# Second output projection of a two-block transformer: the first tile's products split by half of the contraction, and the copies that feed them

## The diff under test

TensorE transposes the convolution's half of both tiles, then opens the first tile's two units one after the other with the products of chunks 4 to 7, in two PSUM banks at once. The transposes of the attention's half stand between these two units. The products of chunks 0 to 3 then close the first unit, and then the second. The second tile is computed as before. The copies are divided by half and no longer by bank: ScalarE copies the convolution's half of both tiles, VectorE the attention's half.

```diff
--- before.py
+++ after.py
@@ -889,13 +889,33 @@
                 mm = pe.matmul(ps[:, 7, 144:216], cc(C_ONE), wrs[:, c * 72:(c + 1) * 72], start=c == 0, stop=c == DC - 1)
             mm.then_inc(wsum_done, 1)
 
-            for half, bank in ((1, 2), (0, 5)):
-                for i in range(TI):
-                    pe.wait_ge(xn_done, 5 + 2 * (1 - half) + i)
-                    for c in range(4):
-                        mm = pe.transpose(ps[:, bank + i, c * P:(c + 1) * P],
-                                          xn3[:, i, (4 * half + c) * P:(4 * half + c + 1) * P], IDN)
-                    mm.then_inc(xt_done, 1)
+            def mixed_features(half, i):
+
+                pe.wait_ge(xn_done, 5 + 2 * (1 - half) + i)
+                for c in range(4):
+                    mm = pe.transpose(ps[:, (5, 2)[half] + i, c * P:(c + 1) * P],
+                                      xn3[:, i, (4 * half + c) * P:(4 * half + c + 1) * P], IDN)
+                mm.then_inc(xt_done, 1)
+
+            for i in range(TI):
+                mixed_features(1, i)
+            pe.wait_ge(hta_done, 5)
+            banks = [unit_bank() for n in range(2)]
+            for n in range(2):
+                chunk_in(WO2 + n)
+                for c in range(4, DC):
+                    pe.matmul(ps[:, banks[n], :], hT3[:, c, 0:P], cview(WO2 + n)[:, c, :], start=c == 4, stop=False,
+                              skip_group_check=True)
+                if n == 0:
+                    for i in range(TI):
+                        mixed_features(0, i)
+            pe.wait_ge(htv_done, 5)
+            for n in range(2):
+                for c in range(4):
+                    mm = pe.matmul(ps[:, banks[n], :], hT3[:, c, 0:P], cview(WO2 + n)[:, c, :], start=False, stop=c == 3,
+                                   skip_group_check=True)
+                mm.then_inc(unit_done[banks[n]], 1)
+
             def x_features(i, n):
 
 
@@ -915,29 +935,21 @@
                                    wrs[:, c * 72:(c + 1) * 72], start=c == 0, stop=c == DC - 1, skip_group_check=True)
                 return mm
 
-            for i in range(TI):
-                pe.wait_ge(hta_done, 5 + i)
-                pe.wait_ge(htv_done, 5 + i)
-                for n in range(2):
-                    if i == 0:
-                        chunk_in(WO2 + n)
-                    if i == 0:
-                        token_unit(hT3, i, cview(WO2 + n), DC)
-                        continue
-                    x_features(0, n)
-                    if n == 0:
-                        token_unit(hT3, i, cview(WO2 + n), DC)
-                        continue
-                    b = unit_bank()
-                    for c in range(DC):
-                        if c == 4:
-                            pe.wait_ge(ld_wr, 16)
-                            logits(0, 0, 1, 0)
-                            logits(0, 1, 2, 0).then_inc(r_lg, 1)
-                            x_features(1, 0)
-                        mm = pe.matmul(ps[:, b, :], hT3[:, c, P:T], cview(WO2 + n)[:, c, :], start=c == 0,
-                                       stop=c == DC - 1, skip_group_check=True)
-                    mm.then_inc(unit_done[b], 1)
+            pe.wait_ge(hta_done, 6)
+            pe.wait_ge(htv_done, 6)
+            x_features(0, 0)
+            token_unit(hT3, 1, cview(WO2), DC)
+            x_features(0, 1)
+            b = unit_bank()
+            for c in range(DC):
+                if c == 4:
+                    pe.wait_ge(ld_wr, 16)
+                    logits(0, 0, 1, 0)
+                    logits(0, 1, 2, 0).then_inc(r_lg, 1)
+                    x_features(1, 0)
+                mm = pe.matmul(ps[:, b, :], hT3[:, c, P:T], cview(WO2 + 1)[:, c, :], start=c == 0,
+                               stop=c == DC - 1, skip_group_check=True)
+            mm.then_inc(unit_done[b], 1)
             logits(1, 0, 3, 0)
             x_features(1, 1)
             logits(1, 1, 4, 1).then_inc(r_lg, 1)
@@ -1337,7 +1349,11 @@
                 act.activation(hT[:, i * W5:(i + 1) * W5], ps[:, 5 + i, :], ACT.Square,
                                scale=HD ** -0.5).then_inc(sq_ok, 1)
             for i in range(TI):
-                to_hT((colB[:, 72:80], None), i, 7 + i, (5, 6))
+                act.wait_ge(xt_done, 5 + i)
+                for c in range(4, DC):
+                    ins = act.activation(hT3[:, c, i * P:(i + 1) * P], ps[:, 2 + i, (c - 4) * P:(c - 3) * P], ACT.Copy,
+                                         scale=colB[:, 72 + c:73 + c])
+                ins.then_inc(hta_done, 1)
             def x_columns(i, n, c1=4):
                 act.wait_ge(xt_done, 9 + 2 * i + n)
                 act.copy(hT3[:, 4 * n:4 * n + c1, i * P:(i + 1) * P],
@@ -1776,7 +1792,11 @@
                     src = dst if half else ps[:, 5 + i, :].rearrange("p (h d) -> p h d", d=HD)
                     dve.tensor_tensor(dst, src, bc(r[:, i * H:(i + 1) * H], HD), ALU.mult).then_inc(xn_done, 1)
             for i in range(TI):
-                to_hT((colB[:, 72:80], None), i, 5 + i, (2, 3))
+                dve.wait_ge(xt_done, 7 + i)
+                for c in range(4):
+                    ins = dve.tensor_scalar(hT3[:, c, i * P:(i + 1) * P], ps[:, 5 + i, c * P:(c + 1) * P],
+                                            colB[:, 72 + c:73 + c], None, ALU.mult)
+                ins.then_inc(htv_done, 1)
             L3 = rL.rearrange("p (i n) -> p i n", i=2)
             E3 = rE.rearrange("p (i e) -> p i e", i=2)
             E4 = rE.rearrange("p (i g e) -> p i g e", i=2, g=8)
```

## The computation

```python
o_attn = nsa_attention(q, gates, k_c, v_c, k_s, kv[:, :, 3], k_w, kv[:, :, 5], rel_bias)
y_conv = b_gate * short_conv(c_gate * u, conv_w[l])
mix = jnp.concatenate([o_attn, y_conv], axis=-1).reshape(b, s, N_MIX_GROUPS, HEAD_DIM)
mix = rms_norm(mix, out_norm_w[l].reshape(N_MIX_GROUPS, HEAD_DIM)).reshape(b, s, D_MIX)
x = x + g1 * (mix @ w_out[l])

h2 = rms_norm(x, norm2_w[l]) * (1 + sc2) + sh2
x = x + g2 * hier_moe(h2, w_group[l], b_group[l], w_expert[l], b_expert[l], w1[l], w3[l], w2[l])
```

## Where the time went without the edit

| what | value |
|---|---|
| time, median of 3 runs (lowest, highest) | 1454.56 us (1453.13, 1458.71) |
| the profiled execution's own time, its span | 1451.01 us, 1449.3 us |
| busy share of the span: TensorE, VectorE, ScalarE | 71%, 32%, 12% |
| bytes moved, mean rate | 503.75 MB, 348 GB/s |
| chain that ended last, by engine | TensorE 50%, DMA 42%, VectorE 4% |
| mean granted TensorE clock | 0.869 of full speed |

### One profiled run, no edit

One profiled execution on the slowest core, in us unless ns is written; L12 is line 12 of the kernel. 1 busy time (PEld: TensorE's weight loads), 2 busy tenths in 40 slices (PEclk: granted clock), 3 DMA queues, 4 the chain that ended last, 5 costly groups with the idle time before them and its releaser, 6 DMA issues.

```text
span 1449.3 us, 14719 instructions
## 1 busy us (share of the span) xinstructions
PE 1033.4 (71%) x5933; PEld 536.0 (37%) x5933; DVE 457.1 (32%) x932; ACT 166.8 (12%) x409; POOL 59.5 (4%) x94
## 2 busy tenths in 40 slices
PE   4999999999999886456565564665645646566366
PEld 1867688655556442122121221212212212122121
DVE  1355476443566362121220211212112112021121
ACT  1132222012332210000000000000000000000000
POOL 4000220011020000000000000000000000000000
PEclk8999999999999998788887887878878888788788
DMA  9946656666535569999999999999999999999996
GB/s 352 367 170 238 239 217 232 232 122 200 200 107 212 212 267 426 428 428 427 427 429 429 428 429 428 430 428 428 429 429 428 428 429 428 430 428 427 429 427 259
DMA packets 78638, 503.75 MB, mean 348 GB/s; under 512 B 5318, under 2 KB 10718, under 8 KB 54020
## 3 DMA queue, kind: packets, MB, share of 16 engines
q1 hardware_dynamic: 75872, 496.22, 83.7%
q0 software_dynamic: 2656, 6.93, 2.1%
q10 hardware_dynamic: 68, 0.02, 0.0%
HBM read 501.54 MB, written 1.61 MB: 347 GB/s over the span
## 4 chain that ended last, share of the span: by engine, by line
PE 50%; DMA 42%; DVE 4%; SPq 3%; issue 1%; ACT 0%; DVEq 0%
DMA arena<-in_w_dram 29%; DMA flex<-in_w_dram 11%; PE ps L531 11%; PE ps L542 11%; PE ps L1010 9%; PE ps L1035 7%; PE ps L985 2%; DMA ring<-in_w_ada_dram 2%; SPq L387 2%; PE ps L1053 1%; SPq L393 1%; PE ps L768 1%; PE ps L663 1%; PE ps L564 1%; PE ps L795 0%
## 5 line engine op out<-in xcount | busy, mean ns | idle before, releaser
L1010 PE MATMUL ps<-ring,arena 128*32 128x512 f32 x1024 | 260.8, 667 | 98.3 <-DMA arena<-in_w_dram 97.3
L1010 PE MATMUL ps<-arena 128*32 128x512 f32 x768 | 260.4, 668 | 97.1 <-DMA flex<-in_w_dram 95.7
L1035 PE MATMUL ps<-arena 128*32 128x512 f32 x384 | 145.2, 734 | 65.1 <-DMA flex<-in_w_dram 64.4
L1035 PE MATMUL ps<-ring,arena 128*32 128x512 f32 x512 | 145.4, 730 | 64.1 <-DMA arena<-in_w_dram 63.3
L542 PE MATMUL ps<-ring,flex 128*128 128x512 f32 (+1 forms) x368 | 157.4, 584 | 0.4 <-ACT flex L1103 0.4
L531 PE MATMUL ps<-flex,ring 128*128 128x256 f32 x640 | 146.2, 385 | 2.2 <-ACT flex L1115 1.5
L1010 PEld LDWEIGHTS ps<-ring,arena 128*32 128x32 f32 x1024 | 66.7, 121 | 178.8 <-issue 174.4
L1010 PE MATMUL ps<-flex,arena 128*32 128x512 f32 x256 | 129.8, 666 | 0.0
L531 PEld LDWEIGHTS ps<-flex,ring 128*128 128x128 f32 x640 | 121.3, 193 | 20.5 <-issue 3.0
L1010 PEld LDWEIGHTS ps<-arena 128*32 128x32 f32 x768 | 60.5, 121 | 177.0 <-issue 172.5
L2007 DVE TENSOR_TENSOR arena<-ps,grow 128x1024 f32<-128x1024 f32 x15 | 18.4, 1225 | 261.1 <-PE ps L1035 261.1
(11 more groups left out here) (385 smaller groups left out, 1031.3 us busy)
## 6 DMA issues: line engine op xcount, KB each, us to landing
ring<-in_w_dram SPq DMA_DIRECT2D x92, 2048.0 KB, 19.8
arena<-in_w_dram SPq DMA_DIRECT2D x69, 2048.0 KB, 24.1
flex<-in_w_dram SPq DMA_DIRECT2D x23, 2048.0 KB, 28.5
ring<-in_w_in_dram SPq DMA_DIRECT2D x17, 2048.0 KB, 10.1
ring<-in_w_ada_dram SPq DMA_DIRECT2D x14, 2048.0 KB, 8.3
ring<-in_w_ada_dram SPq DMA_DIRECT2D x8, 1024.0 KB, 17.8
ring<-in_w_out_dram SPq DMA_DIRECT2D x4, 2048.0 KB, 9.4
ring<-in_w_dram SPq DMA_DIRECT2D x16, 512.0 KB, 13.3
```

Of the source, the lines that this page charges most:

```text
L1010: mm = pe.matmul(ps[32 * e:32 * e + 32, g, :], xe3[:, c, 32 * e:32 * e + 32], mslot(slots[e])[:, c * W5:(c + 1) * W5], start=c == 0, stop= ...
L1035: mm = pe.matmul(ps[32 * e:32 * e + 32, 2 + n, :], actT3[:, j, 32 * e:32 * e + 32], mslot(slots[e])[:, o:o + W5], start=j == 0, stop=j == ...
```

## Forecast, written ahead of the run

Transfers set the end once the experts stream, but the serial chain ahead delays the stream's start. Earlier opening 5.4, plus clock 2.3, less transposes 1.3, gives 6.4 us: 1454.6 to 1448.2 us, range 1445 to 1452.

## On the chip

About level: a run takes 0.43% less time than it did.

| | before | after |
|---|---|---|
| median of 11 runs each (lowest, highest) | 1453.86 us (1451.51, 1459.56) | 1447.23 us (1444.73, 1452.65) |
| ratio after to before, 95% interval | | 0.9957 (0.9943 to 0.9971): 6.3 us less, between 4.2 and 8.3 |
| the profiled execution's own time, its span | 1451.01, 1449.3 us | 1446.94, 1445.2 us |
| busy share of the span: TensorE, VectorE, ScalarE | 71%, 32%, 12% | 72%, 32%, 12% |
| mean granted TensorE clock | 0.869 | 0.874 |

What follows compares the result with a forecast made beforehand.

Steps and rivals of the forecast that it cites:

- The forecast's likeliest outcome: Whole kernel: a time within 0.5% of before, chance 0.68; the point forecast was 0.44% less.
- as such are not the bound: Copies of the two halves: their engines do not bound; how much earlier the second projection ends is what counts.
- An earlier opening by 5.4 us: First tile's projection: products open at about 471.9 us, after ScalarE's copy of the convolution's half, instead of 477.28.
- The transposes inside: First tile's projection: the attention's eight transposes now stand among the products and give back 1.3 us.
- The clock's term: First tile's 32 products: without the idle stretch they run at full pace, 13.8 rather than 16.06 us, 2.3 us gained.
- The way to the end: From the first tile to the stream's end: every step moves by the same 6.4 us, no transfer wait between.
- The way to a slower kernel: First tile's products all at half clock, 27.5 rather than 16.06 us: 7 us later, 1462 us; chance of slower 0.04.

## Review

### Why the prediction was right

**The main cause.** The projection's first product waited for both halves of its operand, and the attention's half comes last, behind VectorE's second norm. The changed kernel gives TensorE half of the products while that norm still runs, and moves the start of the projection from 7.31 to 1.88 us after the first transpose of the mixed features. With that the attention half's norm, which was on the chain of work that ended last, is off it. The kernel became 6.3 us faster (ratio 0.9957, interval 0.9943 to 0.9971); forecast were 6.4 us less, 1448.2 us, from a median of 1454.56 us, and 1447.23 was measured, against 1453.86 for the kernel before in the same runs. The forecast's likeliest outcome was a gain just under half a per cent; 0.43% was measured, with an interval of 0.29 to 0.57% that reaches over the half.

**Both parts of the change are needed.** The copies went by half before as well, the convolution's on VectorE and the attention's on ScalarE; the change exchanges the two engines. With the engines exchanged but the products in the old order, the kernel took 1453.14 us (ratio 0.9998): the early copy of both tiles lay ready from 3.1 us on and the first product still started at 7.34. With the new order but the old copies it took 1454.91 us (ratio 1.0010): the first product then waited until 6.60 us for a copy that VectorE made only after it had computed the inverse root of the attention half's norm. The prediction said that the copies' engines "as such are not the bound"; that is right for the time of the copies and would mislead as a whole, since only on ScalarE, which is idle at that moment, does the early copy come early.

**The terms of the sum.** An earlier opening by 5.4 us was forecast, 5.43 was measured. A gain of 2.3 us by the clock was forecast: from the first product to the second tile, the transposes taken out, the products filled 15.90 us before and 13.85 after, so it was 2.05. The transposes inside were forecast to cost 1.3 us and took 0.87 (from 478.26 to 479.13). 5.43 + 2.05 - 0.87 = 6.61 us, against the 6.4 forecast. The clock's term was forecast 0.25 us too high and the transposes' 0.43 us too high, and as one is added and the other taken off, the two misses nearly cancel; that the sum is so close is in part luck.

**The term of the clock isn't certain in each execution.** Forecast was full pace, because TensorE would no longer stand idle for 3.7 us. In the profiled execution of the changed kernel the granted clock was 1.00 from 470 to 490 us, where before it stood at 0.50 from 475 to 480 us. In the trace of the changed kernel with a delay added behind this stage, the clock was low from 473.3 to 476.8 us, over the transposes and the first products, which took 4.61 us instead of 3.70, and the first tile ended 1.0 us later. The old order varies as well: the products filled 15.90 us in the kernel before and 15.38 with only the copies' engines exchanged. Set against 13.85 and 14.75 us in the two traces of the new order, the change gives back 0.6 to 2 us of clock, by the execution, and the second tile starts 5.1 to 6.6 us earlier. The Trainium skill, on the page "TensorE: Matmul & The Clock Gate", in Part 1, has two clocks, 1.2 GHz for an idle array and 2.4 GHz for a busy one, and calls the number of slow products variable from run to run; the granted clock of 0.50 and 1.00 and these executions agree. Four useless products in the idle stretch of the old kernel, with nothing else changed, made the first tile's products 2.06 us shorter and the kernel 3.3 us faster (interval 1.2 to 5.5). As they also delayed the first product by 0.63 us, the second tile of that trace was 1.4 us earlier and the end of its span 1.1, so the 3.3 us isn't all shown to be the clock's.

**The way to the end.** One for one was forecast, as no wait for a transfer stands between. The chain that ended last bears that out: from the first product to the stream it holds no transfer, neither before nor after (its first one starts at 556.31 and at 540.03 us). From the second tile on the changed kernel was 6.6 us earlier, at the first load of a quarter of an expert's matrix, with which the stream begins, 7.3 and at the end of the span 7.0. The 0.7 us more in the router can't be put down to the change: from the release of the last projection's first weight buffer to this load, six traces took 25.8 to 28.0 us. The changed kernel took 26.95 there, and the kernels with only one half of the change, which gain nothing ahead of it, 26.9 and 27.0 us. Within it the experts' first gather, 24 product instructions on TensorE, took 2.92 us in one trace at a granted clock of 1.00 and 5.31 in another at 0.53. Sixteen useless products, 13.74 us long, put in behind the first tile made the changed kernel 13.1 us slower by the timed runs, and the end of the span, counted from the first transpose, came 13.5 us later: the stream of weights, with its DMA engines busy 9 tenths and more of every slice, starts and ends that much later.

**The way to a slower kernel** was forecast as the first tile's products all at half clock, 7 us. It didn't happen; what happened of it, in the trace with the sixteen products, was 1.0 us.

### What to carry to other kernels

Where a chain of products waits for an operand that comes in halves, open it with the half that is ready, in as many PSUM banks as there are units, and close with the late one; here that paid only because the early half was also copied by an engine that wasn't caught behind the late half's work, so check both and change both. Where a long stream bound by DMA starts behind a serial chain, expect each microsecond of that chain to be one of the kernel (here 13.74 put in, 13.5 measured at the end of the span), however small its stage. Compare stages of two traces from the last point where the programs are alike, and not by absolute times.

### What the runs showed of the hardware

The clock fell after different pauses in different executions. In the kernel before it was still full after the pause of 1.14 us ahead of the first transposes, and fell 0.3 us before the end of the pause of 3.70 us. In four of the other five traces, whose instructions up to there are the same, it fell within the first microsecond after the same pause of 1.14 us, and the eight transposes took 1.7 us instead of 1.26. The mean granted clock of that microsecond was 0.63, 0.69, 0.71 and 0.71 in the four, and 1.00 in the changed kernel's trace, where it never fell in this stage. So after the same instructions and the same pause the clock fell at once in four executions and stayed up in two; what decides it stays open.

What comes ahead of this stage varies as well. The first transpose started at 469.97, 472.84, 476.41, 472.69, 475.56 and 472.92 us in the six traces. From 362 to 398 us TensorE was granted 1.00, 0.95, 0.91, 0.95, 0.95 and 0.95 of its clock. The trace with the highest clock there came first to this stage and the one with the lowest came last; whether the clock is the whole reason was not tested. The kernel before itself spread over 1451.0 to 1458.9 us in 30 runs, more than the effect of the change.
